# Layer 0's second half of the Q and K projection in two halves of the tokens, with unit 0's first four query tiles between the products

### Which function is being tuned?

```python
h = rmsnorm(x, norm_mix[layer])
proj = h @ ev_w_in[i]
q, k, v, u = jnp.split(proj, [qk_w, 2 * qk_w, 2 * qk_w + A_WIDTH], axis=-1)
q = rmsnorm(q.reshape(bsz, seq, 2, A_HEADS, HEAD_DIM), ev_q_gain[i])   # k the same
...
# diff_attention, for a block of 128 queries:
s = einsum(q, k) * scale - slopes * dist          # two maps, causal
p = softmax(s)
a = p[:, 0] - lam * p[:, 1]
out = einsum(a, v)
...
ya = rmsnorm(ya, ev_subln_gain[i]) * (1.0 - lambda_init)
x = x + concat([ya, yb]) @ ev_w_out[i]            # yb: the pooling branch, from u
```

### What does the change do?

In layer 0, half 1 is done in eight steps instead of four: steps 0 to 3 take the four weight quarters for token tiles 0 to 3, steps 4 to 7 take quarters 2, 3, 1 and 0 for token tiles 4 to 7. Quarters 2 and 3 are still in the two buffers; quarters 1 and 0 are loaded from HBM and split a second time (`r` = 8 and 9). Token tiles 0 to 3 are normalized and transposed in steps 4 and 5, which frees their banks. Then query tiles 0 to 3 of unit 0 run between the groups of steps 4 to 7, with scores in banks 0 and 1, transposes in bank 2 and outputs in bank 3; the outputs go to `Y0`. Query tiles 4 to 6 begin among the last transposes. Layer 1's order stays as it was. Below, the lines taken out of ScalarE's and VectorE's programs are left out; most were moved unchanged to an earlier place.

```diff
+        WQ_AT = (0, 10)
+        EARLY = 4
+        def score_at(L, m, n):
+            return 512 * m if L == 0 and n < EARLY else 1024 * m
+        def y_at(n):
+            return Y0[:, n, :] if n < EARLY else Y[:, n % NT, P * (n // NT):P * (n // NT) + P]
...
@@ SyncE
+                for r in range(6):
+                    load_qk(r, r // 4, r % 4)
+                if L == 0:
+                    load_tables()
+                    for r, q in ((6, 2), (7, 3), (8, 1), (9, 0)):
+                        load_qk(r, 1, q)
+                    swap_keys(0)
+                    sp.wait_ge(wq_lo, WQ_AT[1])
+                    load_quarter(0)
...
@@ GpSimd
                     low_w("q0", QWl[0][:], QWs[0][:], QWh0[:])
-                    low_stacks(1, 0, 1)
+                    for n in range(2 * NT - 4, 2 * NT):
+                        qk_power(n)
+                    pool.wait_ge(qk_rs, 2 * NT)
+                    low_stacks(1, 0, 1, 2, 3)
                     low_u(2)
-                    low_stacks(1, 2, 3, 4, 5)
+                    low_stacks(1, 4, 5)
                     low_stacks(2, 0, 1)
...
@@ TensorE
-                    if L == 0 and s == 0:
-                        mix(0)
-                        qk_turn(0, 5)
-                        mix(1)
-                        qk_turn(0, 6)
-                        qk_turn(0, 7)
-                pe.wait_ge(staged[0], 128 * L + 64)
-                pe.wait_ge(stack_lo, STACK_AT[L] + 4)
-                pe.wait_ge(bank_free[L], 2 * NT + 3)
-                for m in range(2):
-                    score(L, m, 0, 0, 0)
-                qk_turn(1, 5)
-                qk_turn(1, 6)
-                for m in range(2):
-                    score(L, m, 0, 0, 1)
-                qk_turn(1, 7)
+                def qk_group(t, q, step):
+                    ts = slice(P * t, P * t + P)
+                    for r in range(2):
+                        last = mm3(bank(t), HH[:, 2 * q + r, ts], HL[:, 2 * q + r, ts], WQh[q % 2 if step < 6 else 1 - q % 2][:, r, :],
+                                   WQl[q % 2 if step < 6 else 1 - q % 2][:, r, :], step % 4 == 0 and r == 0, step % 4 == 3 and r == 1)
+                    if step % 4 == 3:
+                        last.then_inc(qk_pe, 1)
+                    elif step in (0, 1, 4, 5) and t % 4 == 3:
+                        last.then_inc(wq_pe[0], 1)
+                def qk_by_tokens():
+                    for step in range(4):
+                        pe.wait_ge(wq_lo, 4 + step + 1)
+                        for t in range(4):
+                            if step == 0:
+                                pe.wait_ge(bank_free[0], NT + t + 1)
+                                pe.wait_ge(mix_ok, 2)
+                            qk_group(t, step, step)
+                            if step == 0 and t < 2:
+                                mix(2 + t)
+                    pe.wait_ge(mix_ok, 4)
+                    for step, q in ((4, 2), (5, 3), (6, 1), (7, 0)):
+                        if step >= 6:
+                            pe.wait_ge(wq_lo, step + 3)
+                        for t in range(4, NT):
+                            if step == 4:
+                                pe.wait_ge(bank_free[0], NT + t + 1)
+                            qk_group(t, q, step)
+                            k = 4 * (step - 4) + t - 4
+                            if k < 4:
+                                qk_turn(1, k)
+                            if k == 3:
+                                pe.wait_ge(staged[0], 64)
+                                pe.wait_ge(stack_lo, 4)
+                                pe.wait_ge(bank_free[0], 2 * NT + 2)
+                                both_scores(0)
+                            elif k == 5:
+                                both_scores(1)
+                            elif k == 7:
+                                both_scores(2)
+                            elif k == 8:
+                                turn(0, 0, 0, 0)
+                            elif k == 9:
+                                weigh(0)
+                                both_scores(3)
+                            elif k == 10:
+                                turn(0, 0, 0, 1)
+                            elif k == 11:
+                                weigh(1)
+                            elif k == 12:
+                                turn(0, 0, 0, 2)
+                            elif k == 13:
+                                weigh(2)
+                                turn(0, 0, 0, 3)
+                            elif k == 14:
+                                weigh(3)
+                                pe.wait_ge(s_mx[1][0], EARLY + 1)
+                                score(0, 0, 0, 0, EARLY)
+                    qk_turn(1, 4)
+                    pe.wait_ge(t_ea[0][0], EARLY)
+                    pe.wait_ge(o_ok[0], EARLY + 2)
+                    score(0, 1, 0, 0, EARLY)
+                    qk_turn(1, 5)
+                    both_scores(5)
+                    qk_turn(1, 6)
+                    turn(0, 0, 0, EARLY)
+                    qk_turn(1, 7)
+                    both_scores(6)
...
+                qk_half(0)
                 if L == 0:
-                    pe.wait_ge(mix_ok, 4)
+                    mix(0)
+                    qk_turn(0, 5)
+                    mix(1)
+                    qk_turn(0, 6)
+                    qk_turn(0, 7)
+                    qk_by_tokens()
+                else:
+                    qk_half(1)
+                    pe.wait_ge(staged[0], 128 + 64)
+                    pe.wait_ge(stack_lo, STACK_AT[1] + 4)
+                    pe.wait_ge(bank_free[1], 2 * NT + 3)
+                    both_scores(0)
+                    qk_turn(1, 5)
+                    qk_turn(1, 6)
+                    both_scores(1)
...
                         following = stacks_before(0, u + 1)
                         for i in range(NT):
+                            if g + i <= EARLY:
+                                continue
...
@@ ScalarE
+                if L == 0:
+                    qk_square(1, 0)
+                    qk_square(1, 1)
+                    qk_square(1, 2)
+                    qk_out(1, 0)
+                    qk_square(1, 3)
+                    qk_out(1, 1)
+                    split_qk(0, 8)
+                    qk_out(1, 2)
+                    qk_out(1, 3)
+                    for n in range(2):
+                        for m in range(2):
+                            expo(m, 0, n)
+                    split_qk(0, 9)
+                    turned(0, 0, 0)
                     for m in range(2):
+                        expo(m, 0, 2)
+                    turned(0, 0, 1)
+                    scaled(0)
+                    for m in range(2):
+                        expo(m, 0, 3)
+                    high_w("q0", QWh0[:], QWs[0][:])
+                    turned(0, 0, 2)
+                    scaled(1)
+                    qk_square(1, 4)
+                    turned(0, 0, 3)
+                    scaled(2)
+                    qk_square(1, 5)
+                    scaled(3)
+                    qk_square(1, 6)
+                    qk_out(1, 4)
+                    qk_square(1, 7)
+                    for m in range(2):
+                        expo(m, 0, EARLY)
+                    qk_out(1, 5)
+                    next_stack(0, 1, 1, 0, 1)
+                    qk_out(1, 6)
+                    for m in range(2):
+                        expo(m, 0, EARLY + 1)
+                    turned(0, 0, EARLY)
+                    qk_out(1, 7)
+                    next_stack(0, 1, 1, 2, 3)
+                    for n in range(EARLY + 1, TILES0):
...
@@ VectorE
+                    qk_stats(1, 0)
+                    qk_stats(1, 1)
+                    qk_apply(1, 0)
+                    qk_stats(1, 2)
+                    qk_apply(1, 1)
+                    qk_stats(1, 3)
+                    qk_apply(1, 2)
+                    qk_apply(1, 3)
                     att.wait()
+                    biased(0, 0, 0, 0)
+                    biased(1, 0, 0, 0)
+                    split_qk(0, 8)
+                    for n in range(EARLY):
+                        if n + 1 < EARLY:
+                            if n > 0:
+                                dve.wait_ge(c_ok, n)
+                            biased(0, 0, 0, n + 1)
+                        for m in range(2):
+                            dve.wait_ge(s_ex[m][0], n + 1)
+                        denominators(n)
+                        if n + 1 < EARLY:
+                            biased(1, 0, 0, n + 1)
+                        ratio(n)
+                        combine(n)
+                        if n == 1:
+                            split_qk(0, 9)
+                    qk_stats(1, 4)
+                    qk_stats(1, 5)
+                    qk_apply(1, 4)
+                    qk_stats(1, 6)
+                    dve.wait_ge(c_ok, EARLY)
+                    biased(0, 0, 0, EARLY)
```

(241 more changed lines are left out.)

24 lines of the change are left out of this document (7 added, 17 removed).

### Where does the old version spend its time?

One profiled execution on the slowest core, in us unless ns is written; L12 is line 12 of the kernel. 1 busy time (PEld: TensorE's weight loads), 2 busy tenths in 40 slices (PEclk: granted clock), 3 DMA queues, 4 the chain that ended last, 5 costly groups with the idle time before them and its releaser, 6 DMA issues.

```text
span 2168.6 us, 30058 instructions
## 1 busy us (share of the span) xinstructions
PE 2128.9 (98%) x10572; PEld 1774.0 (82%) x10572; DVE 1321.8 (61%) x1725; ACT 900.3 (42%) x1497; POOL 865.6 (40%) x571
## 2 busy tenths in 40 slices
PE   8999899999999999999999999999999999999999
PEld 7877798888888888788888887888888888888887
DVE  4345875775555565457597447766865565555555
ACT  4134875443333333445333137852433333334433
POOL 1022432466677663002063124320576667751000
PEclk9999999999999999999999999999999999999999
DMA  5011421055555556676402120311265554557565
GB/s 193 1 56 51 127 79 30 20 165 201 181 188 166 174 174 233 214 243 191 130 20 59 49 78 21 121 56 39 68 202 188 199 172 155 168 178 278 194 194 194
DMA packets 229534, 295.55 MB, mean 136 GB/s; under 512 B 11824, under 2 KB 133168, under 8 KB 229168
## 3 DMA queue, kind: packets, MB, share of 16 engines
q1 hardware_dynamic: 229136, 294.04, 41.4%
q10 hardware_dynamic: 288, 0.05, 0.0%
HBM read 208.06 MB, written 77.59 MB: 132 GB/s over the span
## 4 chain that ended last, share of the span: by engine, by line
PE 79%; issue 13%; ACT 3%; DVE 2%; POOL 2%; DMA 1%; SPq 0%; POOLq 0%; ACTq 0%; DVEq 0%
PE PS L1591 12%; PE PS L1592 12%; PE PS L1590 12%; PE PS L1617 6%; PE PS L1618 6%; PE PS L1619 6%; PE PS L1119 4%; PE PS L1121 4%; PE PS L1120 4%; PE PS L1203 2%; PE PS L1242 1%; POOL QRS L1009 1%; PE PS L1307 1%; PE PS L1309 1%; PE PS L1308 1%
## 5 line engine op out<-in xcount | busy, mean ns | idle before, releaser
L2198 DVE TENSOR_TENSOR LINEl<-LINE,HIGH 128x1024 fp32r<-128x1024 f32 x154 | 196.0, 1281 | 167.2 <-ACT HIGH L1648 166.8
L1648 ACT ACTIVATE HIGH<-LINE 128x1024 fp32r<-128x1024 f32 x154 | 163.1, 1060 | 236.8 <-PE PS L1619 215.7
L1617 PE MATMUL PS<-HIGH 128*128 128x512 f32 x616 | 240.9, 391 | 3.5 <-ACT KEEP L1648 3.2
L1619 PE MATMUL PS<-HIGH,LINEl 128*128 128x512 f32 x616 | 240.4, 390 | 0.0
L1618 PE MATMUL PS<-LINEl,HIGH 128*128 128x512 f32 x616 | 240.2, 390 | 0.0
L2198 DVE TENSOR_TENSOR SLOTl<-BLOCKS,RING 128x512 fp32r<-128x512 f32 x168 | 157.5, 938 | 93.1 <-ACT RING L1648 88.6
L941 POOL TENSOR_TENSOR ST<-ST 128x512 f32<-128x512 f32 x132 | 192.4, 1458 | 35.5 <-DMA ST<-in_ffn_w_down 26.8
L1648 ACT ACTIVATE RING<-BLOCKS 128x512 fp32r<-128x512 f32 x168 | 105.9, 630 | 227.7 <-PE PS L1592 221.5
L2198 DVE TENSOR_TENSOR SLOTl<-SLOT,RING 128x512 fp32r<-128x512 f32 x126 | 133.4, 1059 | 86.7 <-ACT RING L1648 86.4
L1009 POOL TENSOR_TENSOR QRS<-QMS,EXPO 128x8 f32<-128x8 f32 x32 | 52.2, 1641 | 220.6 <-DVE QMS L2459 220.1
L1617 PEld LDWEIGHTS PS<-HIGH 128*128 128x128 f32 x616 | 116.1, 188 | 28.8 <-issue 4.0
(11 more groups left out here) (426 smaller groups left out, 5716.1 us busy)
## 6 DMA issues: line engine op xcount, KB each, us to landing
LINE<-hidden SPq DMA_DIRECT2D x154, 256.0 KB, 2.7
hidden<-HID SPq DMA_DIRECT2D x44, 512.0 KB, 4.3
ST<-in_ffn_w_down SPq DMA_DIRECT2D x44, 512.0 KB, 4.1
sums<-ST SPq DMA_DIRECT2D x22, 1024.0 KB, 6.0
hidden<-ST SPq DMA_DIRECT2D x22, 1024.0 KB, 6.7
LINE<-sums SPq DMA_DIRECT2D x88, 256.0 KB, 2.9
BLOCKS<-in_ffn_w_gate SPq DMA_DIRECT2D x42, 512.0 KB, 4.0
BLOCKS<-in_ffn_w_up SPq DMA_DIRECT2D x42, 512.0 KB, 5.2
```

The lines of the kernel that those rows point to most:

```text
L1617: pe.matmul(dst, hi[:, 0, ts], hi[:, 1, :], start=j == 0 and not adds_on, stop=False, skip_group_check=adds_on)
L1619: pe.matmul(dst, lo[:, 0, ts], hi[:, 1, :], start=False, stop=j == NJ - 1, skip_group_check=adds_on).then_inc(dn_pe, 1)
L1648: return nc.scalar.activation(dst, src, ACT.Copy, **kw)
L2198: return v.tensor_tensor(dst, src, hi.bitcast(F32), ALU.subtract)
```

### What were the times without the change?

| | |
|---|---|
| median of 3 runs | 2171.35 us |
| profiled execution: its time, its span | 2170.43 us, 2168.6 us |
| granted TensorE clock, mean | 0.999 |
| TensorE products, busy | 2128.9 us (98%) |
| VectorE, busy | 1321.8 us (61%) |
| ScalarE, busy | 900.3 us (42%) |
| GpSimd, busy | 865.6 us (40%) |

### Faster or slower?

About level: a run takes 0.41% more time than it did.

The changed kernel takes 2179.63 us (median of 6 runs, 2178.09 to 2182.90) against 2171.35 us: 8.3 us more, a ratio of 1.0041 with a 95% interval of 1.0030 to 1.0053. It is slower.

The account below looks back on a forecast made before the run. TensorE, idle 9.3 us from 200 to 260 us waiting for VectorE and ScalarE, bounds the gain; 4.3 + 4 to 8, less 9.3, is -1 to +3 us: no measurable change, leaning slower, 2172.6 us, range 2166.5 to 2178.5.

Parts of the forecast that it names:

- The early need for the weights: Step 2, third weight quarter: wanted at about 176.7 us, ready on VectorE at 181.0 us, so 4.3 us of new idle time.
- the cost of a wait was taken to be its idle time: At step 2's wait for its weights: the sum added 4.3 us of idle time and nothing for slower products.
- The tail: Last four projected tokens' powers on GpSimd, 6.6 us in a row, tiles 4 and 5 between: 4 to 8 us idle.
- the copy that waits for the square: Scaling of each output tile on ScalarE: the prediction's sum has no term for this wait.
- The reloaded quarters: Two weight quarters loaded again: 1.2 us of VectorE each, fitting beside products.
- the expected gain of up to 9.3 us: TensorE's idle time from 200 to 260 us, at the first query tiles: all that the new order can win.

### Why was the prediction wrong?

The forecast was no measurable change: 2172.6 us, in a range of 2166.5 to 2178.5 us. The kernel takes 2179.63 us. The main cause of the slower time is that the new order needs the third weight quarter after eight groups of products instead of sixteen, while VectorE still prepares it behind other work. TensorE stands still for 4.3 us, its granted clock then falls to 0.50 (1.2 GHz), and the next twelve products take 5.28 us instead of 2.67 us. With that wait alone put into the old order the kernel took 2177.49 us against 2170.72 us, 6.8 us more; with the third and fourth quarters split earlier in the new order it took 2171.74 us, 7.9 us below the changed kernel's 2179.63 us.

- **The early need for the weights: right, to the tenth.** The prediction worked out that step 2, the third weight quarter for token tiles 0 to 3, would want its weights at about 176.7 us and have them at 181.0 us, 4.3 us of idle time. The trace has a wait of 4.29 us that ends at 181.11 us.
- **The step that failed: the cost of a wait was taken to be its idle time.** The sum added 4.3 us for it and left the clock at full speed, without a reason. Behind the idle time the clock was at half, which costs 2.6 us more. A second, shorter fall follows the 3.2 us wait at query tile 4 (granted clock 0.71 from 235 to 240 us). In the stretch that the prediction read, the trace of before has no such fall: idle pieces are at most 1.2 us long there, and the granted clock is 1.00. Further on the same trace has one. A wait of 2.25 us ends at 870.16 us, and from 871.5 to 874.5 us the clock is at 0.50; 14 products stand in the 5 us of the first row below, and 23 in those of the second (the granted clock is the third number from the end). So the trace at hand showed that a wait can cost more than its idle time:

```profile
870.00:875.00 5.00, 4.84 (x14) 3.88 (x15) 2.01 (x2) 2.68 (x6) 0.00 (x0) 0.66 0.86 320
875.00:880.00 5.00, 5.00 (x23) 4.13 (x22) 2.45 (x2) 1.86 (x2) 0.00 (x0) 1.00 0.55 170
```

- **The tail: the size was right, its cause was not.** The prediction kept 4 to 8 us of idle time for the last four projected token tiles and query tiles 4 and 5, and blamed four powers of 1.64 us in a row on GpSimd. From 160 us to the first output block, 92.54 us, TensorE is busy for 79.68 us, so idle for 12.9 us; less the 4.3 us and a wait of 0.6 us that both kernels have, 8.0 us are left, all of it behind 220 us and at the top of the 4 to 8 us, against 9.2 us before. The powers did not run in a row; they started at 221.5, 224.3, 226.5 and 229.7 us, each waiting for VectorE. The largest piece, 3.2 us, was the combination of tile 4 queued behind tile 5's minima on VectorE: combined first, the wait was 0.3 us, and 2.2 us of it came back as a wait for a DMA of keys.
- **A second step that failed, a term put at nothing: the copy that waits for the square.** The change makes ScalarE wait between the square and the copy of each output tile. Added alone to the old order, it made the kernel take 2172.73 us, 2.0 us more; between the first output block and the end of the attention it costs 1.9 us.
- **The reloaded quarters cost no wait, as predicted.** TensorE does not wait for them at steps 6 and 7, and VectorE spends 1.22 us on each.

In the terms of the forecast's sum: the idle time came to 4.3 + 8.0 - 9.2 = 3.1 us, the top of its -1 to +3 us. From 160 us to the first output block TensorE's products take 79.68 us, against 76.53 us before for nearly the same number (390 and 391 in the profiles): 3.15 us more at the lower clock, where the sum had nothing. The square's wait is 1.9 us, where it also had nothing. Together that is 8.15 us.

The runs give the same by another way. Where the first output block starts, before is at 246.3 us, the changed kernel at 252.5 us, and the new order with the early split at 244.8 us. So the early wait, with its fall of the clock, costs 252.5 - 244.8 = 7.7 us; the early query tiles by themselves win 246.3 - 244.8 = 1.5 us; and the square's wait loses 1.9 us after that. 7.7 - 1.5 + 1.9 = 8.1 us, where the medians differ by 8.3 us. Outside this account stands a fall of the clock behind that block, near 355 us, which the changed kernel's profile has and that of the early split has not. Of the expected gain of up to 9.3 us little was left: with the early split TensorE is still idle for 7.5 us where it was for 9.2 us, and 7.2 us of that lie behind 220 us, at the last projected tiles and query tiles 4 to 6, which have no other products beside them.

### What carries over to other kernels?

When products are reordered, list for each operand the new time at which it is wanted and the time at which its producer, with the queue ahead of it, has it; the producer's order has to move with the consumer's. Price a wait of several microseconds on a busy TensorE higher than its idle time: here 4.3 us of idle time cost about 7 us. Read the granted clock over the whole trace at hand before a wait is priced, not only over the stretch that changes. Work hidden at one place often lets the next tile wait instead, so follow the chain to the first place where there is enough other work beside it.

### What did the runs show of the hardware?

- A wait of 4.29 us brought the granted clock to 0.50 and cost 2.6 us of slower products, in the changed kernel and in the old order with the wait alone. The length of the wait alone does not tell whether the clock falls. A wait of 2.25 us in the kernel before and one of 1.84 us in the changed kernel were followed by 0.50; waits of 2.28 and 1.84 us in the new order with the early split were not. Idle pieces of up to 1.2 us, 9.2 us of them between 200 and 246 us, left the clock at 1.00 in the kernel before; in the old order with the wait added, idle pieces of up to 1.04 us were followed by 0.50 from 228.5 to 231.5 us.
- The same VectorE operation, the combination of 640 columns, took 0.88 us when it ran ahead of GpSimd's split of the keys, 1.99 us beside it, and 2.97 us before the change, where it stood beside another GpSimd split. The Trainium skill ("SBUF — State Buffer", section "Who interferes with whom") says that a VectorE operation with both inputs in SBUF contends with GpSimd's reads on a shared port pair. The trace agrees that the two slow each other: GpSimd's two rows took 5.24 us beside it and 4.90 us behind it. The slowed combination looks held back until GpSimd's row ends: it ended 0.67 us behind the end of that row before the change (232.81 and 232.14 us), and 0.68 us behind it in the changed kernel (234.46 and 233.78 us).
